# A decoder layer on 8 cores: the last product in two banks of 256 columns, and the right halves of the output scaled by VectorE

## The chip, the cores and the metric

The kernel runs on all 8 cores of one Trainium2 chip, each with its own 256 rows of the sequence, and no core waits for another. A time is the device time of the slowest core in microseconds. The kernel before takes 553.89 us, the median of 3 runs (553.56 to 554.44).

## The reference, cut to what matters

One layer of a decoder with D_MODEL = 1024 and 2048 positions: gated linear attention beside a cross-attention into 256 memory tokens, their output projection, then a squared-ReLU MLP and a final RMSNorm. The change touches only the end of this:

```python
def sq_relu_mlp(h, w_up, w_down):
    u = jax.nn.relu(h @ w_up)
    return (u * u) @ w_down
...
        x = x + jnp.concatenate([y_mix, y_mem.astype(y_mix.dtype)], axis=-1) @ w_out[i]
        x = x + sq_relu_mlp(rms_norm(x, norm_mlp[i]), w_up[i], w_down[i])
    return rms_norm(x, final_norm)

def rms_norm(x, gain):
    x32 = x.astype(jnp.float32)
    y = x32 * lax.rsqrt(jnp.mean(x32 * x32, axis=-1, keepdims=True) + NORM_EPS)
    return (y * gain.astype(jnp.float32)).astype(x.dtype)
```

So the last steps for a row of 1024 values are: add the MLP's product to x, sum the squares over the whole row, take the power -1/2 of the mean, and multiply by that number and by the gain. The number for a row needs the last column of the last product.

## The kernel before, in words

Each core holds its 256 rows as two tiles (t = 0, 1) of 128 rows, one row to a partition. `xres` holds x, `out_rows` the output, `gain_fin` the final gain in all partitions. Columns are handled in halves of 512: j = 0 is the left one, j = 1 the right one.

Every product is made of three matmuls, since each operand is split into a high and a low part (`product`, L1340: high by high, low by high, high by low). Weights come in chunks of 128 x 1024 numbers: a DMA on SyncE's queue brings one, ScalarE writes its high part, VectorE its low part. The program is written by hand as one order of steps for each engine, and semaphores connect them; an engine's instructions run in that order.

The down projection takes 16 pairs of hidden blocks (p = 0 to 15), with a chunk for each j. The four sums, over j and t, stay in four PSUM banks (banks 4 and 5 for the left half of tile 0 and 1, 6 and 7 for the right half) through all p. For p < 15, `down_chunk` does both tiles for one chunk. The last pair, `last_down_chunks` (L1663), goes by tile: left and right of tile 0, then left and right of tile 1, 6 matmuls of 512 columns each, and each bank is passed on as soon as it is complete.

What follows is a chain across engines, for t = 0 and then t = 1:

- VectorE, `mlp_out(j, t)` (L1293): xres = bank x (1 / mean square of the MLP's norm) + xres, 512 columns, one operand in a bank.
- ScalarE, `square` (L699): squares 512 columns of xres and sums them along the row into one column of `ssq`. An activation and a read of its accumulator.
- VectorE, `half_mean_square` (L1306) and `final_mean_square` (L1312): two operations on 128 x 1 numbers that turn the sums of the two halves into the mean square `ms`.
- GpSimd (L677): the power -1/2 of `ms` into `rstd`.
- The gain: GpSimd multiplies the left half of xres by `gain_fin` into `out_rows` (L673), VectorE the right half (`gain`, L1302).
- The scaling by `rstd`: VectorE for the left half (`left_out`, L1319), ScalarE for the right half (`right_out`, L848), both in place in `out_rows`.
- SyncE stores each half (L594 to L598), 256 KB each, in the order left, right of tile 0, then left, right of tile 1, and waits for all four.

Ahead of each of these stands what the engine's own list has before it: VectorE runs `gain` between the two small operations of the mean, and the scaling of tile 0's left half between the two evictions of tile 1.

## Time and profile before

| | |
|---|---|
| median of 3 runs | 553.89 us |
| the profiled execution's own time | 553.57 us |
| its span, slowest core (core 0) | 551.8 us |
| spans of the 8 cores | 550.1 to 551.8 us |
| granted TensorE clock, mean | 0.996 to 0.998 |
| TensorE busy | 543.4 us, 98% |
| VectorE, ScalarE, GpSimd busy | 63%, 54%, 9% |

The span runs from the first to the last instruction of a core; the device time also holds what lies around it. Busy shares are means over the whole span. In the chain of work that ended last, TensorE has 94%. In the timeline, an instruction's start and length are those of the slowest core, and the bracket behind a row says how long the engine was idle and which instruction released it. Instructions of one engine can overlap a little in these records, as the next one starts while the one before drains.

### The profile page before, as it was taken

How to read it: one execution, taken by the hardware profiler on the slowest of the kernel's cores; microseconds unless marked ns; L12 is line 12 of the kernel's file. 1: busy time of each engine (PE TensorE's matmuls, PEld its weight loads, DVE VectorE, ACT ScalarE, POOL GpSimd, SP SyncE). 2: the span in 40 equal slices, each digit the busy share in tenths (PEclk: the TensorE clock that was granted, in tenths of full speed). 3: DMA queues.
4: the chain of work that ended last, by engine and by line, in shares of the span. 5: the costliest groups of instructions: out<-in, count | busy, mean ns of one | idle time of the engine just before them, and what ended most of it. 6: DMA issues, size and time to landing. Idle time of an engine off the chain costs nothing.

```text
span 551.8 us, 9059 instructions; the slowest of 8 cores (550.1 to 551.8 us)
## 1 busy us (share of the span) xinstructions
PE 543.4 (98%) x3510; PEld 495.7 (90%) x3510; DVE 347.7 (63%) x533; ACT 297.9 (54%) x497; POOL 50.7 (9%) x56
## 2 busy tenths in 40 slices
PE   9999999999999999999999999999999999999995
PEld 9999999998888888889889998899998989898983
DVE  4467889899676744446325666567465565555555
ACT  5688987866432423344247644356454454545443
POOL 0011100000124132110001004000000000000002
PEclk9999999999999999999999999999999999999999
DMA  8989374343332311933635167646565555656502
...
DMA packets 25785, 87.82 MB, mean 159 GB/s; under 512 B 3118, under 2 KB 3374, under 8 KB 25488
## 3 DMA queue, kind: packets, MB, share of 16 engines
...
q14 instruction: 13, 0.11, 0.1%
...
## 4 chain that ended last, share of the span: by engine, by line
PE 94%; DMA 2%; ACT 1%; DVE 1%; issue 1%; POOL 0%; POOLq 0%; ACTq 0%
PE banks L1342 28%; PE banks L1347 28%; PE banks L1348 28%; DMA x_rows<-in_hist_rows 2%; PE banks L1495 2%; PE banks L1675 1%; PE banks L1442 1%; PE banks L1430 1%; PE banks L1610 1%; PE banks L1560 1%; PE banks L1588 1%; PE banks L1562 1%; ACT junk L702 1%; PE banks L1419 1%; DVE sums L1018 0%
## 5 line engine op out<-in xcount | busy, mean ns | idle before, releaser
L959 DVE TENSOR_TENSOR w_lo<-raw,w_hi 128x1024 fp32r<-128x1024 f32 (+1 forms) x140 | 173.0, 1242 | 115.1 <-ACT w_hi L683 114.6
L683 ACT ACTIVATE w_hi<-raw 128x1024 fp32r<-128x1024 f32 (+1 forms) x140 | 145.6, 1046 | 129.5 <-PE banks L1342 125.8
L1342 PE MATMUL banks<-m_hi,w_hi 128*128 128x256 f32 x288 | 81.4, 283 | 0.0
L1347 PE MATMUL banks<-m_lo,w_hi 128*128 128x256 f32 x288 | 81.1, 282 | 0.0
L1348 PE MATMUL banks<-m_hi,w_lo 128*128 128x256 f32 x288 | 80.9, 281 | 0.0
L1342 PE MATMUL banks<-wk_hi,w_hi 128*128 128x264 f32 x224 | 64.5, 288 | 0.2 <-ACT g_rows L683 0.2
L1348 PE MATMUL banks<-wk_hi,w_lo 128*128 128x264 f32 x224 | 63.5, 284 | 0.0
L1347 PE MATMUL banks<-wk_lo,w_hi 128*128 128x264 f32 x224 | 63.4, 283 | 0.0
L1347 PEld LDWEIGHTS banks<-m_lo,w_hi 128*128 128x128 f32 x288 | 54.2, 188 | 1.3
L1342 PEld LDWEIGHTS banks<-m_hi,w_hi 128*128 128x128 f32 x288 | 54.2, 188 | 1.2
L1348 PEld LDWEIGHTS banks<-m_hi,w_lo 128*128 128x128 f32 x288 | 54.2, 188 | 0.0
L1342 PE MATMUL banks<-w_hi,u_hi 128*128 128x512 f32 x128 | 50.5, 395 | 0.0
L1348 PE MATMUL banks<-w_hi,u_lo 128*128 128x512 f32 x128 | 50.4, 394 | 0.0
L1347 PE MATMUL banks<-w_lo,u_hi 128*128 128x512 f32 x128 | 50.3, 393 | 0.0
L1342 PE MATMUL banks<-h_hi,w_hi 128*128 128x256 f32 x160 | 45.8, 287 | 0.0
L1347 PE MATMUL banks<-h_lo,w_hi 128*128 128x256 f32 x160 | 45.3, 283 | 0.0
L1348 PE MATMUL banks<-h_hi,w_lo 128*128 128x256 f32 x160 | 45.2, 283 | 0.0
L1342 PE MATMUL banks<-kd_hi,w_hi 128*128 128x512 f32 x112 | 45.1, 402 | 0.0
L1347 PE MATMUL banks<-kd_lo,w_hi 128*128 128x512 f32 x112 | 44.2, 395 | 0.0
L1348 PE MATMUL banks<-kd_hi,w_lo 128*128 128x512 f32 x112 | 44.2, 394 | 0.0
L1342 PEld LDWEIGHTS banks<-wk_hi,w_hi 128*128 128x128 f32 x224 | 42.2, 188 | 0.5 <-issue 0.4
L1347 PEld LDWEIGHTS banks<-wk_lo,w_hi 128*128 128x128 f32 x224 | 42.3, 189 | 0.0
...
## 6 DMA issues: line engine op xcount, KB each, us to landing
...
```

Source lines behind the costliest of these rows:

```text
L683: return nc.scalar.activation(to, source, ACT.Copy, **more)
L702: nc.scalar.activation(junk[:, 0:source.shape[-1]], source, ACT.Square, accum_out=ssq[:, e:e + 1])\
L959: return nc.vector.tensor_tensor(to, a, b, ALU.subtract)
L1342: first = pe.matmul(to, left[0], right[0], start=start, stop=False)
L1347: pe.matmul(to, left[0], right[1], start=False, stop=False)
L1348: return pe.matmul(to, left[1], right[0], start=False, stop=stop)
L1419: last = pe.matmul(bank(name)[:, h % 2 * OWN:(h % 2 + 1) * OWN], w2_parts[:, h * DK:(h + 1) * DK], g_parts[:], start=True, stop=True)
L1430: last = pe.transpose(bank(name)[:, h * P:(h + 1) * P], sums[:, t // 2 % 2, h, t % 2 * P:(t % 2 + 1) * P], ident[:])
L1442: last = pe.transpose(bank(step)[:, n * OWN + t * P:n * OWN + (t + 1) * P], source[:, t, k * P:(k + 1) * P], ident[:])
L1495: last = pe.matmul(bank(name)[:, h % 2 * WIDE:h % 2 * WIDE + cols], keys[:, h, :], queries[:, h, 0:cols], start=True, stop=True)
L1560: pe.matmul(to, attention[:, c, h * P:(h + 1) * P], v[:, c, h * DV:(h + 1) * DV], start=True, stop=False)
L1562: last = pe.matmul(to, q[:, h, c * P:(c + 1) * P], (state_mid if c else state_in)[:, h, :], start=False, stop=True)
```

## The change

- The right half of tile 1 loses its last pair from bank 7. Its sum over p = 0 to 14 is complete one step earlier and is passed on then. The product of p = 15 goes into two banks that held hidden blocks before, 0 and 1, 256 columns each (names `("last", 0)` and `("last", 1)`), and each is passed on when it is complete.
- VectorE adds the first part of that half to xres ahead of its other evictions, and the two pieces of 256 columns behind them (`last_mlp_out`). The mean of tile 1 is made of three sums of squares instead of two: `three_quarters` adds the first piece's.
- VectorE's multiply by the gain is gone. For tile 0, GpSimd multiplies the right half too, and VectorE scales it (`right_out(0)`, a tensor_scalar). For tile 1, VectorE does both with one instruction, xres x rstd x gain (`right_out(1)`, a scalar_tensor_tensor).
- ScalarE scales the left halves (`left_out`), both after all of its squares.
- The stores go right, left, right, left.

```diff
-NORMS = E_FIN + 2 * TILES
+E_LAST = E_FIN + 2 * TILES
+NORMS = E_LAST + 1
+LAST_OUT = (1, TILES - 1)
...
+    if what == "down_last":
+        return [(piece, ("last", piece)) for piece in range(2)]
...
             for t in range(TILES):
-                for j, ready in enumerate((out_left_ready, out_right_ready)):
+                for j, ready in ((1, out_right_ready), (0, out_left_ready)):
                     at = slice(512 * j, 512 * (j + 1))
                     sp.wait_ge(ready, t + 1)
                     sp.dma_start(out[:, t, at], out_rows[:, t, at]).then_inc(out_stored, 16)
...
+                if t == 0:
+                    pool.wait_ge(*read(("down", 1, t)))
+                    nc.gpsimd.tensor_tensor(out_rows[:, t, 512:], xres[:, t, 512:], gain_fin[:, 512:], ALU.mult)\
+                        .then_inc(right_gained, 1)
                 pool.wait_ge(fin_ms_ready, t + 1)
...
-            def right_out(t):
+            def left_out(t):
                 act.wait_ge(rstd_ready, E_FIN - TILES + t + 1)
-                act.wait_ge(right_gained, t + 1)
-                copy(out_rows[:, t, 512:], out_rows[:, t, 512:], scale=rstd[:, E_FIN + t:E_FIN + t + 1])\
-                    .then_inc(out_right_ready, 1)
-
+                act.wait_ge(left_gained, t + 1)
+                copy(out_rows[:, t, 0:512], out_rows[:, t, 0:512], scale=rstd[:, E_FIN + t:E_FIN + t + 1])\
+                    .then_inc(out_left_ready, 1)
...
             for t in range(TILES):
                 for j in range(2):
-                    act.wait_ge(*read(("down", j, t)))
-                    square(E_FIN + 2 * t + j, xres[:, t, 512 * j:512 * (j + 1)])
-                    if t and j == 0:
-                        right_out(t - 1)
-            right_out(TILES - 1)
+                    if (j, t) != LAST_OUT:
+                        act.wait_ge(*read(("down", j, t)))
+                        square(E_FIN + 2 * t + j, xres[:, t, 512 * j:512 * (j + 1)])
+            for piece in range(2):
+                act.wait_ge(*read(("last", piece)))
+                square((E_LAST - 1, E_LAST)[piece], xres[:, TILES - 1, 512 + 256 * piece:768 + 256 * piece])
+            for t in range(TILES):
+                left_out(t)
...
+            def last_mlp_out(piece):
+
+                name, t, at = ("last", piece), TILES - 1, slice(512 + 256 * piece, 768 + 256 * piece)
+                dve.wait_ge(*full(name))
+                emptied(nc.vector.scalar_tensor_tensor(out=xres[:, t, at], in0=bank(name)[:, 0:256],
+                                                       scalar=mlp_inv_ms[:, t:t + 1], in1=xres[:, t, at],
+                                                       op0=ALU.mult, op1=ALU.add), name)
...
-            def gain(t):
-                dve.wait_ge(*read(("down", 1, t)))
-                multiply(out_rows[:, t, 512:], xres[:, t, 512:], gain_fin[:, 512:]).then_inc(right_gained, 1)
...
+            def three_quarters(t):
+                e = E_LAST - 1
+                dve.wait_ge(ssq_ready, e + 1)
+                dve.wait_ge(half_ms_ready, t + 1)
+                nc.vector.scalar_tensor_tensor(out=half_ms[:, t:t + 1], in0=ssq[:, e:e + 1], scalar=1.0 / D,
+                                               in1=half_ms[:, t:t + 1], op0=ALU.mult, op1=ALU.add)\
+                    .then_inc(half_ms_ready, 1)
+
             def final_mean_square(t):
-                at, second = slice(E_FIN + t, E_FIN + t + 1), E_FIN + 2 * t + 1
+                at, second = slice(E_FIN + t, E_FIN + t + 1), E_FIN + 2 * t + 1 + (t == TILES - 1)
                 dve.wait_ge(ssq_ready, second + 1)
-                dve.wait_ge(half_ms_ready, t + 1)
+                dve.wait_ge(half_ms_ready, t + 1 + (t == TILES - 1))
                 nc.vector.scalar_tensor_tensor(out=ms[:, at], in0=ssq[:, second:second + 1], scalar=1.0 / D,
                                                in1=half_ms[:, t:t + 1], op0=ALU.mult, op1=ALU.add).then_inc(fin_ms_ready, 1)
-            def left_out(t):
+            def right_out(t):
+                if t == TILES - 1:
+                    dve.wait_ge(*read(("last", 1)))
+                else:
+                    dve.wait_ge(*read(("down", 1, t)))
                 dve.wait_ge(rstd_ready, E_FIN - TILES + t + 1)
-                dve.wait_ge(left_gained, t + 1)
-                nc.vector.tensor_scalar(out_rows[:, t, 0:512], out_rows[:, t, 0:512], rstd[:, E_FIN + t:E_FIN + t + 1], None,
-                                        ALU.mult).then_inc(out_left_ready, 1)
+                if t == 0:
+                    dve.wait_ge(right_gained, 1)
+                    nc.vector.tensor_scalar(out_rows[:, t, 512:], out_rows[:, t, 512:], rstd[:, E_FIN:E_FIN + 1], None,
+                                            ALU.mult).then_inc(out_right_ready, 1)
+                    return
+                nc.vector.scalar_tensor_tensor(out=out_rows[:, t, 512:], in0=xres[:, t, 512:],
+                                               scalar=rstd[:, E_FIN + t:E_FIN + t + 1], in1=gain_fin[:, 512:],
+                                               op0=ALU.mult, op1=ALU.mult).then_inc(out_right_ready, 1)
...
             dve.wait_ge(gain_fin_loaded, 16)
-            for t in range(TILES):
-                mlp_out(0, t)
-                if t:
-                    left_out(t - 1)
-                mlp_out(1, t)
-                half_mean_square(t)
-                gain(t)
-                final_mean_square(t)
-            left_out(TILES - 1)
+            mlp_out(*LAST_OUT)
+            mlp_out(0, 0)
+            mlp_out(1, 0)
+            half_mean_square(0)
+            mlp_out(0, 1)
+            final_mean_square(0)
+            dve.wait_ge(*read(("down",) + LAST_OUT))
+            last_mlp_out(0)
+            last_mlp_out(1)
+            half_mean_square(1)
+            right_out(0)
+            three_quarters(1)
+            final_mean_square(1)
+            right_out(1)
...
+                    ends = p == UPS // 2 - (2 if (j, t) == LAST_OUT else 1)
                     last = product(bank(name), (u_hi[:, slot, at], u_lo[:, slot, at]), (wh[:, n, :], wl[:, n, :]),
-                                   p == 0 and n == 0, p == UPS // 2 - 1 and n == 1)
+                                   p == 0 and n == 0, ends and n == 1)
...
                 for t in range(TILES):
-                    down_products(p, j, t)
+                    last = down_products(p, j, t)
+                    if p == UPS // 2 - 2 and (j, t) == LAST_OUT:
+                        filled(last, ("down", j, t))
...
                     for j in range(2):
                         if t == 0:
                             wait_chunk(("down", p, j))
-                        filled(down_products(p, j, t), ("down", j, t))
+                        if (j, t) != LAST_OUT:
+                            filled(down_products(p, j, t), ("down", j, t))
+                wh, wl = halves(("down", p, 1), 2)
+                for piece in range(2):
+                    name, cols = ("last", piece), slice(256 * piece, 256 * (piece + 1))
+                    bank_free(pe, name)
+                    for n in range(2):
+                        slot, at = (2 * p + n) % U_RING, slice((TILES - 1) * P, TILES * P)
+                        last = product(bank(name)[:, 0:256], (u_hi[:, slot, at], u_lo[:, slot, at]),
+                                       (wh[:, n, cols], wl[:, n, cols]), n == 0, n == 1)
+                    filled(last, name)
```

The order of the instructions on VectorE, from the first eviction of the down projection on. Before (bank_full4 to bank_full7 say which bank is awaited; L1299 is `mlp_out`, L956 `gain`, L1316 the mean):

```order
L1299 SCALAR_TENSOR_TENSOR xres<-banks,mlp_inv_ms,xres 128x512 [waits ssq_ready,bank_full4,gain_fin_loaded]
L1299 SCALAR_TENSOR_TENSOR xres<-banks,mlp_inv_ms,xres 128x512 [waits ssq_ready,bank_full6]
L1309 TENSOR_SCALAR half_ms<-ssq 128x1 [waits ssq_ready]
L956 TENSOR_TENSOR out_rows<-xres,gain_fin 128x512 [waits bank_read6]
L1316 SCALAR_TENSOR_TENSOR ms<-ssq,half_ms 128x1 [waits half_ms_ready,ssq_ready]
```

and now (L1317 is `mlp_out`, L1338 the mean):

```order
L1317 SCALAR_TENSOR_TENSOR xres<-banks,mlp_inv_ms,xres 128x512 [waits ssq_ready,bank_full7,gain_fin_loaded]
L1317 SCALAR_TENSOR_TENSOR xres<-banks,mlp_inv_ms,xres 128x512 [waits ssq_ready,bank_full4]
L1317 SCALAR_TENSOR_TENSOR xres<-banks,mlp_inv_ms,xres 128x512 [waits ssq_ready,bank_full6]
L1323 TENSOR_SCALAR half_ms<-ssq 128x1 [waits ssq_ready]
L1317 SCALAR_TENSOR_TENSOR xres<-banks,mlp_inv_ms,xres 128x512 [waits ssq_ready,bank_full5]
```

The eviction of bank 7 has moved ahead of bank 4's, and the multiply by the gain is gone from between the small operations of tile 0.

The rest of VectorE's list. Before (L1322 is `left_out`, the scaling):

```order
L1299 SCALAR_TENSOR_TENSOR xres<-banks,mlp_inv_ms,xres 128x512 [waits ssq_ready,bank_full5]
L1322 TENSOR_SCALAR out_rows<-out_rows,rstd 128x512 [waits left_gained,rstd_ready]
L1299 SCALAR_TENSOR_TENSOR xres<-banks,mlp_inv_ms,xres 128x512 [waits ssq_ready,bank_full7]
L1309 TENSOR_SCALAR half_ms<-ssq 128x1 [waits ssq_ready]
L956 TENSOR_TENSOR out_rows<-xres,gain_fin 128x512 [waits bank_read7]
L1316 SCALAR_TENSOR_TENSOR ms<-ssq,half_ms 128x1 [waits half_ms_ready,ssq_ready]
L1322 TENSOR_SCALAR out_rows<-out_rows,rstd 128x512 [waits left_gained,rstd_ready]
```

and now (L1307 is `last_mlp_out`, L1349 and L1352 are `right_out(0)` and `right_out(1)`, L1330 is `three_quarters`):

```order
L1338 SCALAR_TENSOR_TENSOR ms<-ssq,half_ms 128x1 [waits half_ms_ready,ssq_ready]
L1307 SCALAR_TENSOR_TENSOR xres<-banks,mlp_inv_ms,xres 128x256 [waits bank_full0,bank_read7]
L1307 SCALAR_TENSOR_TENSOR xres<-banks,mlp_inv_ms,xres 128x256 [waits bank_full1]
L1323 TENSOR_SCALAR half_ms<-ssq 128x1 [waits ssq_ready]
L1349 TENSOR_SCALAR out_rows<-out_rows,rstd 128x512 [waits right_gained,rstd_ready,bank_read6]
L1330 SCALAR_TENSOR_TENSOR half_ms<-ssq,half_ms 128x1 [waits half_ms_ready,ssq_ready]
L1338 SCALAR_TENSOR_TENSOR ms<-ssq,half_ms 128x1 [waits half_ms_ready,ssq_ready]
L1352 SCALAR_TENSOR_TENSOR out_rows<-xres,rstd,gain_fin 128x512 [waits rstd_ready,bank_read1]
```

The scaling of tile 0 now stands behind both last evictions and ahead of the two operations that end tile 1's mean.

The end of GpSimd's list. Before (L674 is a multiply by the gain, L678 the power):

```order
L644 TENSOR_TENSOR h_lo<-y_rows,h_hi 128x4x128 [waits y_hi_ready] x4
L674 TENSOR_TENSOR out_rows<-xres,gain_fin 128x512 [waits bank_read4,gain_fin_loaded]
L678 TENSOR_TENSOR rstd<-ms,minus_half 128x1 [waits fin_ms_ready]
L674 TENSOR_TENSOR out_rows<-xres,gain_fin 128x512 [waits bank_read5]
L678 TENSOR_TENSOR rstd<-ms,minus_half 128x1 [waits fin_ms_ready]
```

and now (L678 and L682 are multiplies, L686 the power):

```order
L648 TENSOR_TENSOR h_lo<-y_rows,h_hi 128x4x128 [waits y_hi_ready] x4
L678 TENSOR_TENSOR out_rows<-xres,gain_fin 128x512 [waits bank_read4,gain_fin_loaded]
L682 TENSOR_TENSOR out_rows<-xres,gain_fin 128x512 [waits bank_read6]
L686 TENSOR_TENSOR rstd<-ms,minus_half 128x1 [waits fin_ms_ready]
L678 TENSOR_TENSOR out_rows<-xres,gain_fin 128x512 [waits bank_read5]
L686 TENSOR_TENSOR rstd<-ms,minus_half 128x1 [waits fin_ms_ready]
```

A second multiply, for the right half of tile 0 (bank_read6), has come in ahead of tile 0's power.

## Rows read from the trace of the kernel before

**Rows 1.** The page's head and its busy time by engine (busy us, share, instructions).

```profile
span 551.8 us, 9059 instructions; the slowest of 8 cores (550.1 to 551.8 us)
PE 543.4 (98%) x3510; PEld 495.7 (90%) x3510; DVE 347.7 (63%) x533; ACT 297.9 (54%) x497; POOL 50.7 (9%) x56
```

**Rows 2.** Timeline, slowest core: start us, us, engine, line, operation [idle before <-releaser].

```profile
541.83 1.30 POOL L674 TENSOR_TENSOR out_rows<-xres,gain_fin 128x512 f32<-128x512 f32 x1 [196.56 <-DVE xres L1299]
542.26 0.75 DVE L1299 SCALAR_TENSOR_TENSOR xres<-banks,mlp_inv_ms,xres 128x512 f32<-128x512 f32 x1 [0.58 <-PE banks L1348]
543.05 0.69 DVE L956 TENSOR_TENSOR out_rows<-xres,gain_fin 128x512 f32<-128x512 f32 x1
544.05 0.56 POOL L678 TENSOR_TENSOR rstd<-ms,minus_half 128x1 f32<-128x1 f32 x1 [0.92 <-DVE ms L1316]
544.64 0.49 DVE L1322 TENSOR_SCALAR out_rows<-out_rows,rstd 128x512 f32<-128x512 f32 x1
544.72 1.54 POOL L674 TENSOR_TENSOR out_rows<-xres,gain_fin 128x512 f32<-128x512 f32 x1
545.06 0.75 DVE L1299 SCALAR_TENSOR_TENSOR xres<-banks,mlp_inv_ms,xres 128x512 f32<-128x512 f32 x1
545.84 0.97 DVE L956 TENSOR_TENSOR out_rows<-xres,gain_fin 128x512 f32<-128x512 f32 x1
545.91 0.61 ACT L702 ACTIVATE junk<-xres 128x512 bf16<-128x512 f32 x1
546.43 0.19 ACT L702 ACTIVATION_READ_ACCUMULATOR junk<-xres 128x1 f32 x1
546.73 0.15 DVE L1316 SCALAR_TENSOR_TENSOR ms<-ssq,half_ms 128x1 f32<-128x1 f32 x1
546.96 0.57 POOL L678 TENSOR_TENSOR rstd<-ms,minus_half 128x1 f32<-128x1 f32 x1 [0.70 <-DVE ms L1316]
547.56 0.72 ACT L683 ACTIVATE out_rows<-out_rows,rstd 128x512 f32<-128x512 f32 x1 [0.94 <-POOL rstd L678]
547.56 0.49 DVE L1322 TENSOR_SCALAR out_rows<-out_rows,rstd 128x512 f32<-128x512 f32 x1 [0.68 <-POOL rstd L678]
```

**Rows 3.** Timeline of TensorE: a 256-column pair, first and last matmul of bank 7.

```profile
530.56 0.28 PE L1342 MATMUL banks<-m_hi,w_hi 128*128 128x256 f32 x1
530.68 0.28 PE L1347 MATMUL banks<-m_lo,w_hi 128*128 128x256 f32 x1
543.45 0.40 PE L1342 MATMUL banks<-w_hi,u_hi 128*128 128x512 f32 x1
544.62 0.40 PE L1348 MATMUL banks<-w_hi,u_lo 128*128 128x512 f32 x1
```

**Rows 4.** Timeline of SyncE's queue at the last two stores.

```profile
548.08 0.81 SPq L598 DMA_DIRECT2D out<-out_rows  x2
```

**Rows 5.** Windows: busy us of each engine, granted clock, DMA share, GB/s.

```profile
548.90:550.60 1.70, 0.00 (x0) 0.00 (x0) 0.00 (x0) 0.00 (x0) 0.00 (x0) 0.68 0.99 308
```

**Rows 6.** Timeline of GpSimd and VectorE where a copy meets a multiply.

```profile
180.85 1.48 POOL L630 TENSOR_TENSOR queries<-q,query_dec 128x384 f32<-128x384 f32 x1 [5.56 <-ACT query_dec L781]
181.42 1.07 DVE L1106 COPY queries<-q 128x256 f32<-128x256 f32 x1
```

**Rows 7.** Groups of instructions by line and form: count | busy us, mean ns | idle.

```profile
L972 DVE SCALAR_TENSOR_TENSOR m_lo<-banks,gains,m_hi 128x256 fp32r<-128x256 f32 x16 | 6.7, 476 | 1.4 <-ACT m_hi L683 1.4
L972 DVE SCALAR_TENSOR_TENSOR wk_lo<-first_raw,gain_mix,wk_hi 128x528 fp32r<-128x528 f32 x8 | 6.1, 769 | 1.9 <-ACT wk_hi L683 1.9
L683 ACT ACTIVATE u_hi<-u_square 128x256 fp32r<-128x256 f32 x32 | 13.1, 410 | 2.5 <-DVE u_square L956 2.5
L644 POOL TENSOR_TENSOR h_lo<-y_rows,h_hi 128x512 fp32r<-128x512 f32 x4 | 7.3, 1843 | 44.1 <-ACT h_hi L683 44.1
```

**Rows 8.** Timeline of VectorE: one small operation waits for the one before.

```profile
448.47 0.16 DVE L977 TENSOR_SCALAR ms<-ssq 128x1 f32<-128x1 f32 x1 [0.58 <-ACT junk L702]
448.66 0.16 DVE L1291 RECIPROCAL mlp_inv_ms<-ms 128x1 f32<-128x1 f32 x1
```

## The prediction

> **What bounds the kernel now.** I read the busy shares first. TensorE is busy for 543.4 us of a span of 551.8 us [rows 1], so time moves if its work moves, or if what stands before its first or behind its last matmul moves. The reader should then ask where the edit lies: every row that it changes stands behind the last weight chunk, so the place is the tail. The timeline of the slowest core shows it. The last matmul starts at 544.62 and lasts 0.40, so TensorE ends at 545.02 [rows 3], and 6.8 us of the span follow. They are one chain [rows 2]: VectorE adds the last bank into xres (545.06, 0.75 us); ScalarE squares it (545.91 to the end of the accumulator read at 546.62); VectorE forms the mean (546.73); GpSimd raises it to -1/2 (546.96, 0.57 us, ready at 547.53); ScalarE and VectorE scale the last two halves (both start at 547.56; 0.49 and 0.72 us); SyncE issues two stores back to back, done at 548.89 [rows 4]; their 524 KB flow in 548.9 to 550.6 at 308 GB/s [rows 5]; the span closes at 551.8. The profiled execution took 553.57 us, so 1.77 us lie outside the span; the median shown is 553.89, 0.32 us above. All of this is small: 0.2% of the time, about what a measurement of this kernel can tell from no change, is 1.1 us.
>
> **TensorE's half.** Six matmuls of 512 columns become twelve of 256, and the accumulation in bank 7 stops one chunk earlier. 512 columns advance by (544.62 - 543.45) / 5 = 0.234 us each, 256 columns by 0.12 us (530.56 to 530.68) [rows 3]: 6 x 0.234 = 1.40 against 12 x 0.117 = 1.40 (I take 0.117, half of the 512 step; the row pair rounds to 0.12). So TensorE still ends at 545.02, and the first half is full at about 543.45 + 5 x 0.117 + 0.28 = 544.32. Cost 0. The row pair has the same twelve-loads-for-twelve-matmuls pattern as the new code, so I bound it by 12 x (0.12 - 0.117), under 0.05 us; a stall from the two added bank waits is excluded, as those banks were last used for hidden units read long before.
>
> **VectorE's early eviction.** Bank 7 without its last chunk is full 24 steps before 545.02, at about 539.4. The first of the four old evictions can't start before 540.83 (18 steps before the end), and one eviction lasts 0.75 us [rows 2], so it is hidden, and nothing queued behind it is late. Cost 0.
>
> **The last eviction and square.** Two evictions of 256 columns take the place of one of 512. A scalar_tensor_tensor from a bank with 256 columns lasts 0.476 us [rows 7]. The first half runs from about 544.55 to 545.03, the second from 545.06 to 545.54, 0.27 us earlier than before. ScalarE squares in order: half (0, 1) of xres now leaves VectorE at about 543.66 + 0.75 = 544.41, its square ends at 545.18; a 256-column pass lasts 0.41 us against 0.61 for 512 [rows 2, 7], so the first piece is summed at 545.7 and the last at about 546.26, against 546.62. Taken alone that brings the last mean from 546.73 to about 546.3: 0.44 us won, 0.11 of it because VectorE's old multiply, which ended at 546.81, no longer stands ahead of it.
>
> **GpSimd.** Its queue was multiply, power, multiply, power; it becomes multiply, multiply, power, multiply, power. The first multiply runs 541.83 to 543.13 (1.30 us). The added one finds its input ready (the eviction at 542.26 ends at 543.01) and runs 543.13 to 544.43, if it costs the same 1.30. The first power follows VectorE's mean at 544.41 by 0.23 us (as 546.73 to 546.96), runs 544.64 to 545.20, and the multiply for the second tile's left half, which began at 544.72, now begins at about 545.2 and holds GpSimd to 546.5 [rows 2]. By itself this is still in time for the last power. As bounds for a multiply I have 1.30 and, for the same size in another stage, a mean of 1.84 [rows 7]; I take 1.30, since the row beside an eviction from a bank shows it.
>
> **VectorE's new scaling and who holds it up.** This is the term that decides. right_out(0) is a tensor_scalar from SBUF to SBUF, and now stands in VectorE's queue ahead of the two small operations that make the last mean. It can start at about 545.57, in the middle of GpSimd's 545.2 to 546.5. What happens then? The rows show that these two engines don't overlap on such operands. GpSimd's second multiply started at 544.72, 0.08 behind a VectorE tensor_scalar (544.64, 0.49), and lasted 1.54 instead of 1.30: it lost the 0.24 that the other still had. VectorE's multiply started at 545.84 and lasted 0.97 instead of 0.69: GpSimd ended at 546.26, 0.42 later, and the multiply got going about 0.14 before that end [rows 2]. A VectorE copy of 256 columns that met a GpSimd multiply (180.85, 1.48) lasted 1.07 us [rows 6]. The eviction at 545.06, with one operand in a bank, lay wholly inside a GpSimd multiply and kept its 0.75 [rows 2]. So right_out(0) gets going at 546.5 - 0.14 = 546.36 and ends at 546.85. Behind it stand three_quarters (546.77, as small operations start 0.08 before the end of a large one) and final_mean_square, which waits for it: 0.19 us later, as for the dependent pair at 448.47 and 448.66 [rows 8]. The last mean starts at 546.96, against 546.73: 0.23 us late instead of 0.44 early. The power is ready at 547.76 instead of 547.53.
>
> The Trainium skill, in "SBUF — State Buffer", section "Who interferes with whom", has the rule that VectorE and GpSimd share one port pair, that a tensor_scalar in the two-port mode takes it for its whole length, that an instruction with two SBUF inputs contends with a GpSimd read, and that whichever came first blocks the other. By that rule right_out(0) waits, and the sum is the one below; if it held no lock, the sum would be that of the first rival. The 1.54, 0.97, 1.07 and 0.75 us above agree with it.
>
> **The last scaling and the stores.** right_out(1) is now one scalar_tensor_tensor of 512 columns with two tensors from SBUF. Its nearest row is 0.769 us for 528 columns, so I take 0.75, against 0.49 for the tensor_scalar it replaces [rows 2, 7]. ScalarE's copy stays at 0.72. Before, the first of the two stores could be issued at 547.56 + 0.49 + 0.03 = 548.08 [rows 4]; now at 547.79 + 0.75 + 0.03 = 548.57. That is 0.23 from the power and 0.26 from the longer instruction: 0.49 us. The second store follows the first in either kernel. The first tile's two stores also move later, to about 546.88 and 547.27 (ScalarE's copy of its left half now comes after all squares). Their bytes need some 1.7 us, as those of the last pair do [rows 5], from about 0.85 us after the issue, so until about 549.5, just when the last pair's would start (549.4). I take 0, with 0.3 as the other end.
>
> **Sum.** TensorE 0, early eviction 0, faster last half -0.44, overtaken by the wait for GpSimd +0.67, longer scaling +0.26, stores 0: +0.49 us. On the profiled time that is 554.06; on the median, which the comparison uses, 553.89 + 0.49 = **554.4 us**, a slowdown of 0.09%, within what can't be told from no change. The bounds of the terms (scaling 0 to 0.3 longer, stores 0 to 0.3, multiply 1.2 to 1.5) give 554.0 to 554.9 for this case.
>
> **Rivals.**
> A. VectorE's scaling isn't held up. Then three_quarters starts at 545.98 and the last mean at 546.29; GpSimd's multiply ends at 546.5, so the power starts at about 546.6 and is ready at 547.17, first store at 547.98: -0.1 us, 553.8. For it speaks only that the tensor_scalar, as the later of the two, is itself nowhere in these rows; against it the copy's 1.07. Chance 0.2.
> B. Slower beyond the bound: GpSimd's multiplies run at the other stage's mean of 1.84 [rows 7]. Two of them stand in series ahead of VectorE's scaling, so each 0.54 counts twice: +1.08, with the sum +1.57, 555.5. It needs 0.6 more over the two, that is multiplies above 1.6 each. For it speaks that the queue now has no slack; against it that beside the added multiply VectorE only evicts banks, which left 1.30 alone. Chance 0.06.
> C. Stores pile up: the first pair is issued so late that the last pair's bytes queue behind it, +0.3 on top of the sum, 554.7. Chance 0.14; it shares the forecast's sign and size.
>
> The forecast itself has 0.6. No case reaches 1.1 us faster: even with the last power at 547.17 the longer scaling takes most back. I leave 0.05 for a measurement that strays down, and 0.1 for slower, B and straying up; 0.85 for within 0.2%. The range is 553.5 to 555.2: A with 0.3 of scatter below (the runs shown spread over 0.9), the forecast and C with the same above, and it leaves out most of B.
>
> **What would show it.** In the changed profile: twelve 256-column matmuls and the same 0.04 from TensorE's end to the last eviction; an eviction on bank 7 near 539.5; two GpSimd multiplies in a row, about 1.3 each; the tensor_scalar recorded with about 1.3 us instead of 0.49 and ending just behind GpSimd's third multiply; the last mean 1.94 us after TensorE's end instead of 1.71; a last VectorE instruction of 0.75. A tensor_scalar of 0.49 that starts inside the multiply makes A right. Multiplies above 1.6 us make B. A gap between the last issue and the span's end above 3.0 us makes C. The prediction is wrong if the last issue comes earlier after TensorE's end than before, or if anything ahead of 539 us moved.

## The result, and the profile after

After takes 555.38 us (median of 20 runs, 554.26 at the lowest), before 553.92 (20 runs on the same chip). These medians differ by 1.46 us. Some executions, in which the cores of one die show a lower granted clock and the time is 3% to 13% longer, are left out of the ratios and of the mean spans from here on. The ratio is 1.0021, 95% interval 1.0014 to 1.0027: the kernel is slower by 1.16 us, between 0.8 and 1.5. The prediction had 554.4, at +0.49, and put 0.85 on a change of less than 0.2%. Set on the 553.89 that it started from, the ratio makes 555.05, just inside its range of 553.5 to 555.2; the median itself, 555.38, is just outside. Direction and tail mechanism came out as worked; the size is more than twice the forecast, and the rest of this document is about the part that was missed.

The head of the page of after and its busy times [rows 1]:

```profile
span 553.3 us, 9078 instructions; the slowest of 8 cores (551.2 to 553.3 us)
PE 543.3 (98%) x3516; PEld 494.7 (89%) x3516; DVE 347.6 (63%) x534; ACT 298.2 (54%) x499; POOL 51.5 (9%) x57
```

TensorE is busy for as long as before, and the span is 1.5 us longer. The timeline of the slowest core, core 3, answers to [rows 2 to 4]:

```profile
539.84 0.75 DVE L1317 SCALAR_TENSOR_TENSOR xres<-banks,mlp_inv_ms,xres 128x512 f32<-128x512 f32 x1 [0.24 <-PE banks L1384]
543.41 1.29 POOL L682 TENSOR_TENSOR out_rows<-xres,gain_fin 128x512 f32<-128x512 f32 x1
544.65 0.15 DVE L1338 SCALAR_TENSOR_TENSOR ms<-ssq,half_ms 128x1 f32<-128x1 f32 x1
545.07 0.28 PE L1384 MATMUL banks<-w_hi,u_lo 128*128 128x256 f32 x1
545.41 1.26 POOL L678 TENSOR_TENSOR out_rows<-xres,gain_fin 128x512 f32<-128x512 f32 x1
545.79 0.14 DVE L1323 TENSOR_SCALAR half_ms<-ssq 128x1 f32<-128x1 f32 x1
545.85 1.10 DVE L1349 TENSOR_SCALAR out_rows<-out_rows,rstd 128x512 f32<-128x512 f32 x1
546.51 0.19 ACT L710 ACTIVATION_READ_ACCUMULATOR junk<-xres 128x1 f32 x1
546.87 0.15 DVE L1330 SCALAR_TENSOR_TENSOR half_ms<-ssq,half_ms 128x1 f32<-128x1 f32 x1
547.13 0.16 DVE L1338 SCALAR_TENSOR_TENSOR ms<-ssq,half_ms 128x1 f32<-128x1 f32 x1
547.37 0.56 POOL L686 TENSOR_TENSOR rstd<-ms,minus_half 128x1 f32<-128x1 f32 x1 [0.70 <-DVE ms L1338]
547.97 0.72 ACT L691 ACTIVATE out_rows<-out_rows,rstd 128x512 f32<-128x512 f32 x1 [0.66 <-POOL rstd L686]
548.05 0.75 DVE L1352 SCALAR_TENSOR_TENSOR out_rows<-xres,rstd,gain_fin 128x512 f32<-128x512 f32 x1 [0.76 <-POOL rstd L686]
548.83 0.81 SPq L602 DMA_DIRECT2D out<-out_rows  x2
```

The early eviction is there (539.84), and so are GpSimd's two multiplies in a row (the second at 543.41, 1.29). VectorE's scaling of the first tile starts at 545.85, inside GpSimd's third multiply, is recorded with 1.10 us for an instruction that took 0.49 before [rows 2], and ends 0.28 behind the multiply's end at 546.67. ScalarE's last sum was there at 546.70, yet the last mean starts only at 547.13, since VectorE's queue stood behind the held scaling. The last scaling takes 0.75.

The windows behind it answer to [rows 5] (busy us of PE, its loads, VectorE, ScalarE, GpSimd; granted clock; DMA share; GB/s):

```profile
548.00:549.00 1.00, 0.00 (x0) 0.00 (x0) 0.75 (x1) 0.69 (x1) 0.00 (x0) 0.95 1.20 281
549.00:550.00 1.00, 0.00 (x0) 0.00 (x0) 0.00 (x0) 0.00 (x0) 0.00 (x0) 0.50 0.95 203
550.00:551.00 1.00, 0.00 (x0) 0.00 (x0) 0.00 (x0) 0.00 (x0) 0.00 (x0) 0.50 1.08 287
551.00:552.00 1.00, 0.00 (x0) 0.00 (x0) 0.00 (x0) 0.00 (x0) 0.00 (x0) 0.50 0.81 180
552.00:553.30 1.30, 0.00 (x0) 0.00 (x0) 0.00 (x0) 0.00 (x0) 0.00 (x0) 0.50 0.08 27
```

The four stores now flow as one heap from 548 to 552. Before, the first tile's bytes were gone when the last tile's came, as this window of its core 0 shows:

```profile
548.00:548.50 0.50, 0.00 (x0) 0.00 (x0) 0.05 (x1) 0.28 (x1) 0.00 (x0) 1.00 0.00 0
```

On the core of after the span ends 3.66 us behind the last issue (553.3 - 549.64), against 2.91 before (551.8 - 548.89).

One core is a poor witness: between two cores of one execution the distance from the last issue to the span's end differs by up to 1.35 us. So the two kernels are compared below by means over the eight cores. All columns but the first are read from TensorE's end; "mean" is the start of VectorE's last mean.

| mean of 8 cores, profiled execution | TensorE's end | mean | power ready | last issue ends | last issue to span's end |
|---|---|---|---|---|---|
| before | 544.06 | +1.70 | +2.49 | +3.85 | 3.08 |
| after | 544.43 | +1.78 | +2.58 | +4.29 | 3.33 |
| difference | +0.37 | +0.08 | +0.09 | +0.44 | +0.25 |

The difference has three parts: 0.44 in the tail that the prediction is about, 0.25 behind the last issue, and 0.37 ahead of TensorE's end, where the prediction said that nothing would move. The first repeats to 0.01 us between kernels with the same tail (after, e4 and e5); the other two come from one execution of each and had to be tested.

### The profile page after: what moved, and what is told of

Its sections match the earlier page's. It is cut to its first block, busy times and chain, and to the rows that moved or that the text cites. A ratio compares the mean times of both kernels' runs of the same rounds, so it can differ in the third digit from the quotient of the medians.

```text
span 553.3 us, 9078 instructions; the slowest of 8 cores (551.2 to 553.3 us)
## 1 busy us (share of the span) xinstructions
PE 543.3 (98%) x3516; PEld 494.7 (89%) x3516; DVE 347.6 (63%) x534; ACT 298.2 (54%) x499; POOL 51.5 (9%) x57
## 3 DMA queue, kind: packets, MB, share of 16 engines
HBM read 86.20 MB, written 1.05 MB: 158 GB/s over the span
## 4 chain that ended last, share of the span: by engine, by line
PE 93%; DMA 3%; ACT 2%; issue 1%; POOL 0%; DVE 0%; SPq 0%; POOLq 0%; ACTq 0%; DVEq 0%
PE banks L1378 28%; PE banks L1383 28%; PE banks L1384 28%; DMA x_rows<-in_hist_rows 2%; PE banks L1531 2%; DMA first_raw<-in_key_weights 1%; PE banks L1478 1%; ACT junk L710 1%; PE banks L1466 1%; PE banks L1646 1%; PE banks L1624 1%; PE banks L1598 1%; PE banks L1596 1%; PE banks L1455 1%; PE banks L1656 0%
## 5 line engine op out<-in xcount | busy, mean ns | idle before, releaser
L1383 PE MATMUL banks<-w_lo,u_hi 128*128 128x512 f32 (+1 forms) x130 | 50.9, 392 | 0.0
L1384 PE MATMUL banks<-w_hi,u_lo 128*128 128x512 f32 (+1 forms) x130 | 50.9, 391 | 0.0
L1378 PE MATMUL banks<-w_hi,u_hi 128*128 128x512 f32 (+1 forms) x130 | 50.9, 391 | 0.0
```

What stands on the lines that cost most here:

```text
L1378: first = pe.matmul(to, left[0], right[0], start=start, stop=False)
L1383: pe.matmul(to, left[0], right[1], start=False, stop=False)
L1384: return pe.matmul(to, left[1], right[0], start=False, stop=stop)
```

## The experiments

Times are medians, beside before on the same chip. Where a time is too coarse I give the **mean span**: the mean of the eight cores' spans, averaged over the runs of a kernel, with its standard error. Before has 551.40 ± 0.05 on the chip of e1 to e4 and 551.38 ± 0.06 on that of e9 to e12; after has 552.08 ± 0.05 on its chip. For before on that chip only the times are on record. Their median over the runs counted is 553.9 us there, against 554.3 and 554.2 on the other two chips, so before's mean span on after's chip was probably 0.3 to 0.4 lower than 551.4, and a difference to after's 552.08 mixes kernel and chip. On the chip of e5 to e8 the granted clock was lower (0.97 to 0.99 against 0.995 to 0.998) and the mean span of before 555.44 ± 0.11, so those four are judged by their traces rather than by a few tenths of their times.

### e1: before, with the first tile's stores late

```
+                    if t == 0:
+                        sp.wait_ge(fin_ms_ready, TILES)
```

> The kernel before, with one wait more: SyncE holds the two stores of tile 0 until the second tile's mean is formed, so they are issued about 1.9 and 2.3 us after TensorE's end instead of 0.1 and 1.0, near where the changed kernel issues them (1.63 and later). All engines' work and both last stores keep their places. Theory S (the first pair's bytes stand in front of the last pair's): the issues still end 3.85 us after TensorE's end, but the span closes 0.25 to 0.8 us later after them, and the time rises by 0.3 to 0.9 us against before. Theory W (the late end of the changed kernel comes from the engines alone, and what stretched between the last issue and the end was that one execution): issue to end stays at the 3.08 us that the 8 cores of before show on average, and the time is the same within 0.2 us.

Measured: 555.29 us against 554.7, ratio 1.0009 (0.9996 to 1.0021); the mean span is 552.17 ± 0.09, 0.77 above before. The issues run from +1.92 to +3.86 us behind TensorE's end: the last one where before has it (+3.85). From it to the span's end it is 3.75 us, against 3.08. Core 0, its queue and its windows:

```profile
546.99 1.94 SPq L600 DMA_DIRECT2D out<-out_rows  x4
548.00:549.00 1.00, 0.00 (x0) 0.00 (x0) 0.07 (x1) 0.31 (x1) 0.00 (x0) 1.00 1.19 246
549.00:550.00 1.00, 0.00 (x0) 0.00 (x0) 0.00 (x0) 0.00 (x0) 0.00 (x0) 1.00 1.01 281
550.00:551.00 1.00, 0.00 (x0) 0.00 (x0) 0.00 (x0) 0.00 (x0) 0.00 (x0) 0.50 1.02 352
551.00:552.00 1.00, 0.00 (x0) 0.00 (x0) 0.00 (x0) 0.00 (x0) 0.00 (x0) 0.50 0.33 111
```

The last pair's bytes wait for the first pair's: at a DMA share (the figure behind the clock) of 1.0 to 1.2 the 1.05 MB take from 548 to some 551.4, where the last pair ended at 550.6 [rows 5]. Nothing else was changed, so late first stores cost 0.7 us when they begin 1.94 us ahead of the end of the last issue. In after it is 2.66 us (+1.63 to +4.29), and what that costs is the question of e2.

### e2: after, without the first tile's stores

It leaves out the stores of tile 0.

```
-                    sp.dma_start(out[:, t, at], out_rows[:, t, at]).then_inc(out_stored, 16)
-            sp.wait_ge(out_stored, 2 * 16 * TILES)
+                    if t:
+                        sp.dma_start(out[:, t, at], out_rows[:, t, at]).then_inc(out_stored, 16)
+            sp.wait_ge(out_stored, 2 * 16)
```

> The changed kernel without the two stores of tile 0 (that half of the output isn't written). Theory S: the issues of the last pair still end 4.3 us after TensorE's end, but issue to end falls from the 3.33 us mean of the changed kernel to 3.1 or less, on every core below 3.5, and the time falls 0.3 to 0.9 us against the changed kernel, so it lies 0.3 to 0.8 us above before. Theory W: issue to end stays at 3.3, and the time stays 1.2 us above before.

Measured: 555.27 us, ratio 1.0013 (0.9997 to 1.0030), mean span 551.98 ± 0.09. The tail is after's (mean +1.78, power +2.58), and without first stores the last issue ends at +4.36. From there to the span's end it is 2.84 us. Set beside after's 3.33 that looks like half a microsecond of queueing, but the figure of one execution doesn't bear it: e4 and e9 below, with the very stores of after, have 2.84 and 3.03. The mean over many runs is the better witness. Take from each kernel's loss in the mean span the delay of its last issue: e2 keeps 0.58 - 0.51 = 0.07, and e4, on the same chip and with after's tail, 0.77 - 0.44 = 0.33. The difference, 0.26 ± 0.1, is the estimate of what the first tile's stores cost; after's own 0.69 - 0.44 = 0.25 agrees but is taken between chips. That stores can collide is shown by e1 more plainly than by this.

### e3: after, with VectorE's scaling of the first tile behind the last mean

```
-            right_out(0)
             three_quarters(1)
             final_mean_square(1)
+            right_out(0)
```

> The changed kernel with right_out(0) moved behind the two small operations that make the second tile's mean. Theory L (VectorE operations with two tensors in SBUF or in the fast form wait for a GpSimd multiply): three_quarters itself has two inputs in SBUF and is held until GpSimd's multiply drains, about 0.2 to 0.3 us longer than its 0.15, and the last mean starts about 1.4 to 1.5 us after TensorE's end instead of 1.78; the issues end about 3.95 instead of 4.29, and the time falls 0.2 to 0.4 us against the changed kernel. If the small operations aren't held, the mean starts at 1.25 and GpSimd's own multiply, which ends at 1.4, sets the power. If instead the order on VectorE doesn't matter (the mean waits for ScalarE's squares), it stays at 1.7 to 1.8.

Measured: 556.31 us, ratio 1.0018 (1.0002 to 1.0035), mean span 552.57 ± 0.10, the slowest of its group. The timeline of core 2, whose granted clock in the profiled execution was 0.996, shows why moving the scaling helped so little:

```profile
546.25 1.26 POOL L678 TENSOR_TENSOR out_rows<-xres,gain_fin 128x512 f32<-128x512 f32 x1
546.98 0.56 DVE L1330 SCALAR_TENSOR_TENSOR half_ms<-ssq,half_ms 128x1 f32<-128x1 f32 x1 [0.19 <-ACT junk L710]
547.65 0.16 DVE L1338 SCALAR_TENSOR_TENSOR ms<-ssq,half_ms 128x1 f32<-128x1 f32 x1
547.78 0.49 DVE L1349 TENSOR_SCALAR out_rows<-out_rows,rstd 128x512 f32<-128x512 f32 x1
547.88 0.81 POOL L686 TENSOR_TENSOR rstd<-ms,minus_half 128x1 f32<-128x1 f32 x1 [0.36 <-DVE ms L1338]
```

The small operation with two tensors from SBUF is held by GpSimd's multiply just as a large one is: 0.56 us in place of 0.15, to the multiply's end (547.51). The mean wins some 0.3 us (+1.45 instead of +1.78), and then GpSimd's power meets the scaling that now runs behind the mean and takes 0.81 in place of 0.56, so that the power wins 0.10 (+2.49) and the last issue 0.08 (+4.21, where I had expected 3.95). The contention is not removed by the order, only passed on. The Trainium skill, in "SBUF — State Buffer", section "Who interferes with whom", says that a VectorE instruction with two SBUF inputs contends with a GpSimd instruction that reads SBUF, that one with a single SBUF input outside the two-port modes does not, and that the order of issue decides who waits. The trace agrees at this size too: 0.56 for the one, and 0.14 for the half mean (one input) at 545.79 in after, in the middle of a multiply.

That leaves the time open: 1.17 us above before in the mean span, with the last issue only 0.36 later. The move also delays the first tile's stores, whose issue now starts at +2.10, 2.11 us ahead of the end of the last one. By the reckoning of e2 the rest is 1.17 - 0.36 = 0.81 ± 0.1, the size of e1's 0.77 at 1.94 us and not of e4's 0.33 at 2.66. So queueing stores fit as what took the gain away; no run tests it in this kernel by itself.

### e4: after, with the first tile's right half multiplied on VectorE again

```
-                if t == 0:
-                    pool.wait_ge(*read(("down", 1, t)))
-                    nc.gpsimd.tensor_tensor(out_rows[:, t, 512:], xres[:, t, 512:], gain_fin[:, 512:], ALU.mult)\
-                        .then_inc(right_gained, 1)
...
+            dve.wait_ge(*read(("down", 1, 0)))
+            multiply(out_rows[:, 0, 512:], xres[:, 0, 512:], gain_fin[:, 512:]).then_inc(right_gained, 1)
```

> The changed kernel with the gain multiply of tile 0's right half given back to VectorE, in the idle stretch between the evictions (1, 0) and (0, 1). GpSimd then has multiply, power, multiply, power as before. Theory L: GpSimd's multiply of tile 1 starts 0.3 us before TensorE's end instead of 0.1 after, ends near +1.0, so VectorE's scaling of tile 0 is released near +0.9 and ends near +1.35; the last mean starts at +1.45 instead of +1.78, the first store goes out at +1.4 instead of +1.63, the issues end near +4.0, and the time falls 0.2 to 0.5 us against the changed kernel. If GpSimd's added multiply weren't what counts, the mean would stay at +1.78.

Measured: 555.37 us, ratio 1.0012 (0.9997 to 1.0026), mean span 552.17 ± 0.05, 0.77 above before. The tail is after's to 0.01 us: mean +1.78, power +2.58, last issue +4.29. I had reckoned without VectorE's own queue. GpSimd is free earlier, but its power waits for the first tile's mean, and that still stands behind the eviction of half (0, 1); so the third multiply begins when it did. In this order the added multiply on GpSimd costs nothing.

### e8: e4, with the first tile's mean ahead of that eviction

```
-            mlp_out(0, 1)
             final_mean_square(0)
+            mlp_out(0, 1)
```

> The changed kernel with the gain multiply of tile 0's right half on VectorE and, this time, the mean of tile 0 formed ahead of the eviction (0, 1), as before did. With the gain alone moved, nothing changed (mean at +1.78), since GpSimd's power waited for that mean, which VectorE formed at -0.69, behind the eviction. Theory L: now the mean is formed at -1.2, the power ends at -0.4, GpSimd's multiply of tile 1 runs -0.3 to +1.0, VectorE's scaling of tile 0 is released near +0.85 and ends at +1.32, and the last mean starts at +1.45 to +1.6 (ScalarE's squares, 0.2 later as the eviction is, are then last); the first store goes out near +1.35, the issues end at 4.0 to 4.1, and the mean span is 0.2 to 0.4 below the changed kernel. If the lock isn't what holds the mean, it stays at +1.78 or rises by the 0.2 of the later squares.

Measured: 562.99 us against 560.56, ratio 1.0030 (1.0007 to 1.0054), mean span 556.52 ± 0.19 (after there: 556.53). The diff is against e4. Core 0, where TensorE ends at 545.93:

```profile
545.61 1.26 POOL L678 TENSOR_TENSOR out_rows<-xres,gain_fin 128x512 f32<-128x512 f32 x1
546.44 0.72 DVE L1345 TENSOR_SCALAR out_rows<-out_rows,rstd 128x512 f32<-128x512 f32 x1
547.52 0.16 DVE L1334 SCALAR_TENSOR_TENSOR ms<-ssq,half_ms 128x1 f32<-128x1 f32 x1 [0.29 <-ACT junk L706]
```

The scaling is recorded with 0.72 instead of 1.10, and VectorE now waits for ScalarE's sum (the 0.29) rather than ScalarE for VectorE. That measures the wait. In e8 ScalarE's last sum is there at +1.57 and the mean starts 0.03 behind it, at +1.60; in after the sum is there at +1.35 and the mean starts only at +1.78. So the wait for GpSimd costs after 1.78 - 1.35 - 0.03 = 0.40 us. E8 wins 0.19 of it (last issue +4.10 instead of +4.29), since its last eviction of a whole half, and with it ScalarE's squares, comes 0.2 later. Gain and mean were moved together on top of e4, so what the earlier mean would give with the multiply left on GpSimd is not tested. No time shows the 0.19 on this chip.

### e7: after, with the last scaling as a tensor_scalar

It leaves out the gain of the right half of the second tile.

```
-                nc.vector.scalar_tensor_tensor(out=out_rows[:, t, 512:], in0=xres[:, t, 512:],
-                                               scalar=rstd[:, E_FIN + t:E_FIN + t + 1], in1=gain_fin[:, 512:],
-                                               op0=ALU.mult, op1=ALU.mult).then_inc(out_right_ready, 1)
+                nc.vector.tensor_scalar(out_rows[:, t, 512:], xres[:, t, 512:], rstd[:, E_FIN + t:E_FIN + t + 1], None,
+                                        ALU.mult).then_inc(out_right_ready, 1)
```

> The changed kernel, its last VectorE instruction a tensor_scalar (xres x rstd) instead of the scalar_tensor_tensor with the gain as a second tensor; the gain is left out of the right half of tile 1. Theory T (the longer form is worth 0.26 us of the tail): the instruction lasts 0.49 instead of 0.75, the issues end at 4.03 to 4.05 instead of 4.29 after TensorE's end, and the mean span falls 0.2 to 0.3. If ScalarE's copy of the left half, which lasts 0.72 and starts at the same time, sets the stores, the issues end at 4.2 to 4.29 and nothing is won.

Measured: 562.71 us against 560.56, ratio 1.0033 (1.0011 to 1.0055), mean span 556.88 ± 0.16. Core 5:

```profile
549.69 0.49 DVE L1352 TENSOR_SCALAR out_rows<-xres,rstd 128x512 f32<-128x512 f32 x1 [0.75 <-POOL rstd L686]
```

0.49 for 0.75, and the last issue at +4.03 for +4.29: the term +0.26 is read off exactly. The mean span did not follow; it came out higher by 0.35 ± 0.24, which at this chip's scatter is no finding.

### e6: before, with the second half's two banks alone

The diff is that of the change without its moves of the output's work: the twelve matmuls, the two evictions and squares, and the three-step mean; VectorE keeps both multiplies and scales the left halves, ScalarE the right, the first tile's ahead of its last squares.

> The kernel before with the first part of the change alone: the last product in two banks of 256 columns, evicted and squared in two pieces, the mean from three sums. The gain multiplies, both scalings and the stores stay as before: VectorE still scales tile 0's left half and multiplies tile 1's right half by the gain. Theory Q (the halves only help an engine that isn't waiting for something else): VectorE's tensor_scalar of tile 0 runs into the time of the first piece's eviction, the second is evicted at +0.5 to +1.0 after TensorE's end, ScalarE has right_out(0) and both squares in a row, and the last mean starts at +1.8 to +2.0 instead of 1.70: issues end at 3.95 to 4.15, 0.1 to 0.3 us more than before. Rival H (half the columns, half the time behind the last matmul): the mean starts at +1.35 to +1.45 and the issues end 0.3 us earlier.

Measured: 562.24 us against 560.56, ratio 1.0024 (1.0002 to 1.0045), mean span 556.52 ± 0.17. The mean comes at +2.02, the power at +2.82, the last issue at +4.18. So the two banks by themselves made the tail slower by 0.33 us, not faster by 0.44. Core 4, where TensorE ends at 546.17:

```profile
546.46 0.71 ACT L687 ACTIVATE out_rows<-out_rows,rstd 128x512 f32<-128x512 f32 x1
547.98 0.18 ACT L706 ACTIVATION_READ_ACCUMULATOR junk<-xres 128x1 f32 x1
548.19 0.16 DVE L1340 SCALAR_TENSOR_TENSOR ms<-ssq,half_ms 128x1 f32<-128x1 f32 x1 [0.17 <-ACT junk L706]
```

On all eight cores the last mean waits for ScalarE's last sum, which is there at +1.99 instead of +1.60: ScalarE has the scaling of the first tile's right half (0.71 us) and then two passes in a row in front of it, as the expectation had it. VectorE's multiply ends at +1.79; with the two small steps behind it, 0.26 us apart in after, the mean could not have come before about +1.97 either (an estimate from these rows). So the halves gain nothing until both are out of the way: ScalarE's scaling, which the change puts behind the squares, and VectorE's multiply, which it takes away. The mean span rose by 1.08 ± 0.20, much more than the tail's 0.33, though the first tile's stores leave as early as before's (+0.13).

### e5: after, repeated beside e6 to e8

```
(no edit)
```

> The changed kernel, unedited, beside before on one chip. The tail of both is now known from one execution each; what isn't is how much of the 1.2 us lies there. If all of it is the tail (+0.44 until the issues end, +0.25 behind them), the mean span over the 8 cores of the undisturbed runs is 0.7 us above that of before, and the time 0.7 above. If the rest of the kernel also became slower, both are 1.2 above.

Measured: 562.25 us against 560.56, ratio 1.0028 (1.0005 to 1.0052), mean span +1.09 ± 0.21. The loss of the first comparison came back, on another chip. The 1.09 is nearer to the 1.2 that I had put on a loss elsewhere as well than to the 0.7 of the tail alone, and within two standard errors of both. The tail's offsets are those of after within 0.01, and the last issue is followed by 2.85 us in the mean of the eight cores, one more sign that the 3.33 of after's profile is not fixed to its code.

### What was left: the 0.37 ahead of TensorE's end

Counting TensorE's records in the traces showed a difference too regular to be scatter. From its 2500th record to its 3400th (about 382 to 523 us, the MLP, where the change has no line) **every** core of before and e1 takes 140.67 us, and every core of after and e2 to e8 takes 141.00. From the 200th to the 2500th it is the other way round: 354.0 (median core) in before and e1, 353.65 in after. What these kernels differ by at that place is an address. The square of one more piece needs one more column in three small tables (ssq, ms, rstd): 25 floats, which rounded to 32 bytes take 128 bytes a table instead of 96. Everything laid out behind them moves by 96 bytes: the base, the address within a partition of the first large tensor behind them (`kd_hi`), goes from 84,224 to 84,320. E6, which has the old moves of the output but the new column, has 141.00 too. Three kernels tested that, all by this edit:

```
-        sb("to_64_bytes", [P, 8])
+        sb("to_64_bytes", [P, 16])
```

**e9: after, 32 bytes further (base 84,352).**

> After, with 32 bytes more of padding ahead of the tensors that lie behind the norms, so that they stand again at a multiple of 64 bytes, as before, and not at 32 beside one. Nothing else differs. The norms grew by one column in after, and rounding made that a shift of all later tensors by 96 bytes. Theory (address): the MLP stretch, TensorE's records 2500 to 3400, lasts 140.67 us on every core as in before, not 141.00 as in after; records 200 to 2500 take 354.0, not 353.65. The tail stays that of after: last mean 1.78 us behind TensorE's end, last issue 4.29. The ratio to before is then that of the tail alone, +0.4 to +0.7 us. Rival (the code or the waits of after do it): 141.00 and 353.65 stay, and with them the whole of the loss, +1.1 us.

**e10: before, 32 bytes further (base 84,256).**

> Before, with 32 bytes more of padding at the same place, so that the tensors behind the norms stand at 32 beside a multiple of 64 bytes, as in after. Nothing else differs. Theory (address): the MLP stretch lasts 141.00 us on every core, records 200 to 2500 take 353.65, and TensorE's end comes 0.0 to 0.4 us later with before's own tail (last mean 1.70 behind it, last issue 3.85). Rival: 140.67 and 354.0, and the time of before within 0.2 us.

**e12: e8, 32 bytes further (base 84,352).**

> The kernel e8 (after, with the first tile's right half multiplied on VectorE and its mean made ahead of the eviction of half (0, 1)), with the padding of e9. Theory: e8's tail (last mean 1.59 us behind TensorE's end, last issue 4.10) and the MLP stretch of before (140.67), so the loss against before is that of the tail alone: 0.2 to 0.4 us, against 1.1 in e8. Rival (addresses do nothing): the loss of e8 again, 1.0 us or more.

| base | kernels | records 200 to 2500, median core | records 2500 to 3400 | time, ratio to before |
|---|---|---|---|---|
| 84,224 | before, e1, e11 | 354.0 | 140.67 | 1 |
| 84,256 | e10 | 354.35 | 140.67 | 554.97 us, 1.0012 (1.0003 to 1.0022) |
| 84,320 | after, e2, e4 | 353.65 to 353.75 | 141.00 | 555.38 us, 1.0021 (1.0014 to 1.0027) (after) |
| 84,352 | e9 | 352.0 | 140.50 | 553.03 us, 0.9966 (0.9951 to 0.9981) |
| 84,352 | e12 | 352.2 | 140.50 | 552.59 us, 0.9969 (0.9957 to 0.9980) |

Before took 554.4 us on the chip of e9 to e12. That addresses matter is shown, and by more than I looked for: 32 bytes of padding take about 2.8 us off after (mean span 549.29 ± 0.13 for 552.08 on another chip), which makes it faster than before on one chip (551.38). That the rule is "a multiple of 64 bytes", as I had it, is refuted twice: e10 kept 140.67, and e9 did not return to before's figures but to quicker ones. The tail of e9 is after's (mean +1.76, last issue +4.26), that of e12 is e8's (+1.62, +4.11). The parts of e9 add up: -2.0 and -0.17 in the two stretches, -0.23 from the 3400th record to TensorE's end and +0.41 in the tail make -2.0 against before, where the mean span has -2.09. Where the time sits is shown by TensorE's groups, here core 1 of before, e10, after and e9, from 141 to 260 us for the first two rows of each and from 382 to 523 us for the third (count | busy us, mean ns | idle):

```profile
L1342 PE MATMUL banks<-kd_hi,w_hi 128*128 128x512 f32 x95 | 38.1, 402 | 0.0
L1347 PE MATMUL banks<-kd_lo,w_hi 128*128 128x512 f32 x95 | 37.5, 395 | 0.0
L1348 PE MATMUL banks<-w_hi,u_lo 128*128 128x512 f32 x100 | 39.4, 394 | 0.0
```

```profile
L1342 PE MATMUL banks<-kd_hi,w_hi 128*128 128x512 f32 x96 | 38.8, 404 | 0.0
L1347 PE MATMUL banks<-kd_lo,w_hi 128*128 128x512 f32 x96 | 38.1, 396 | 0.0
L1348 PE MATMUL banks<-w_hi,u_lo 128*128 128x512 f32 x100 | 39.6, 396 | 0.0
```

```profile
L1378 PE MATMUL banks<-kd_hi,w_hi 128*128 128x512 f32 x95 | 38.2, 402 | 0.0
L1383 PE MATMUL banks<-kd_lo,w_hi 128*128 128x512 f32 x96 | 38.0, 395 | 0.0
L1384 PE MATMUL banks<-w_hi,u_lo 128*128 128x512 f32 x100 | 39.5, 395 | 0.0
```

```profile
L1378 PE MATMUL banks<-kd_hi,w_hi 128*128 128x512 f32 x97 | 38.5, 397 | 0.0
L1383 PE MATMUL banks<-kd_lo,w_hi 128*128 128x512 f32 x98 | 38.2, 389 | 0.0
L1384 PE MATMUL banks<-w_hi,u_lo 128*128 128x512 f32 x100 | 38.9, 389 | 0.0
```

Same instruction, same shape, same clock (1.00 in these windows), no idle time, and 5 to 6 ns less for one matmul in e9. The starts of these matmuls are closer by the same 5 to 6 ns (227 ns instead of 233 for those on kd_lo), so it is their pace. Some 288 of them (95 to 98 of each of three kinds) make 1.4 to 1.7 us of the 1.65 that lie between 353.65 and 352.0. By stages the sign changes: the 256-column matmuls on m_hi and m_lo took 282 ns in before, 280 in e10 and 283 in e9. Why the address matters, and by which rule, no run here tells: the shift moves what all engines and transfers read and write behind the base, not TensorE's operands alone.

### e11: before, with the last power made by ScalarE

ScalarE forms it behind its last square; GpSimd's last power and VectorE's last mean are gone (their lines and the waits are left out here). One line more, ahead of the final squares, preloads the function table.

```
+            nc.scalar.preload_act_table_set("natural_log_exp_and_others")
...
+            nc.scalar.activation(ms[:, E_FIN + last:E_FIN + last + 1], ssq[:, e:e + 1], ACT.Ln, scale=1.0 / D,
+                                 bias=half_ms[:, last:last + 1]).then_inc(fin_ms_ready, 1)
...
+            nc.scalar.activation(rstd[:, E_FIN + last:E_FIN + last + 1], ms[:, E_FIN + last:E_FIN + last + 1], ACT.Exp,
+                                 scale=-0.5).then_inc(rstd_ready, 1)
```

> Before, with the second tile's last mean and its power made by ScalarE (Ln with scale 1/D and the half mean as bias, then Exp with scale -0.5) right behind its last square, in place of VectorE's mean and GpSimd's power. It takes the wait for VectorE's multiply and two passages between engines out of the chain. Theory: power ready about 2.2 us behind TensorE's end instead of 2.49, last issue at 3.55 instead of 3.85, and the time 0.2 to 0.3 us less than before. Rival: the two functions cost as much as what they replace (each near ScalarE's smallest pass), or VectorE's multiply ends as late as the power, and the last issue stays at 3.8 to 3.9.

Measured: 554.06 us against 554.4, ratio 0.9993 (0.9984 to 1.0003); mean span 551.04 ± 0.05 for 551.38 ± 0.06. Core 3, where TensorE ends at 544.34:

```profile
545.75 0.19 ACT L703 ACTIVATION_READ_ACCUMULATOR junk<-xres 128x1 f32 x1
545.97 0.30 ACT L948 ACTIVATE ms<-ssq,half_ms 128x1 f32<-128x1 f32 x1
546.30 0.20 ACT L951 ACTIVATE rstd<-ms 128x1 f32<-128x1 f32 x1
546.54 0.49 DVE L1332 TENSOR_SCALAR out_rows<-out_rows,rstd 128x512 f32<-128x512 f32 x1 [0.42 <-ACT rstd L951]
```

The power is ready at +2.16 instead of +2.49 and the last issue ends at +3.52 instead of +3.85. The mean span falls by 0.34 ± 0.08, all of it the tail. So what is won in the tail arrives at the end one for one, when the first tile's stores stay early; the ratio of times alone can't tell it from no change.

## Why the prediction was right and where it was wrong

**TensorE's half: right.** Twelve matmuls of 0.12, and 0.04 us from TensorE's end to the start of the last eviction: nothing is lost there; busy time is equal to 0.1 us [rows 1, 3].

**Early eviction: right.** It ran at 539.84, 5.51 us ahead of TensorE's end where the prediction had about 5.6, and delayed nothing.

**GpSimd: right.** 1.29 and 1.29 for the two in a row, against the 1.30 taken; rival B, above 1.6 each, is out, and e4 shows that the added multiply costs nothing in this order.

**Faster last half, -0.44, and the wait for GpSimd, +0.67: right in kind, both over-sized.** ScalarE's last sum is there at +1.35, where the prediction had it at +1.24, so without the wait the mean would start at +1.38: -0.32 against before's +1.70. The wait then costs 0.40 (e8). The last mean came +0.08 behind before's place, not +0.23. Of the 0.15, the third multiply started and ended earlier than I had it (it ends 1.32 us behind TensorE's end, I had 1.48), the held scaling got going 0.21 instead of 0.14 ahead of the multiply's end, and against these the pair of small operations took 0.26 instead of 0.19. Rival A, no hold-up, is refuted by the record of 1.10. E6 adds what I had not separated: the two banks give nothing as long as ScalarE's scaling stands ahead of its last squares and VectorE's multiply ahead of the mean.

**Longer last scaling, +0.26: right,** exact in e7. A term that I had not listed stands beside it: VectorE starts 0.08 us later behind the power than ScalarE does (548.05 and 547.97), where they started together before [rows 2]. It is there in e7 too (549.69), so it doesn't hang on the instruction's form; its cause stays open. Together, 0.09 + 0.08 + 0.26 = 0.43: the last issue moved by 0.44 where the forecast had 0.49.

**Stores, taken as 0: probably under-sized, by 0.2 to 0.3.** The step that has the first pair's bytes flow until about 549.5, just when the last pair's would start, left no slack and still chose the end 0. E1 shows the mechanism at 1.94 us of distance (0.67 in the trace, 0.77 in the mean span). At after's 2.66 the pair e4 and e2 gives 0.26 ± 0.1. On the chip of e5 to e8 the stores can't be told: e6, with early first stores, keeps 1.08 - 0.33 = 0.75 and e5, with late ones, 1.09 - 0.44 = 0.65, each ± 0.2. The sign that I named for rival C, more than 3.0 us from the last issue to the span's end, was badly chosen: it is met by before itself (3.08) and missed by e4 (2.84), so it tells nothing in a single profile.

**Anything ahead of 539 us: wrong.** This was named as what would refute the prediction, and it happened: the sum held no term for the layout. In after the effects of the address nearly cancel (-0.35 and +0.33, and 0.06 behind the 3400th record), so its net part at this granted clock is about 0. The +0.37 in TensorE's end is then mostly the start: at its 200th record TensorE stands at 28.18 in after and 27.87 in before, and at 27.98 to 28.40 in e9 to e12 whatever the code. That part is the scatter of an execution.

So 0.44 us lie in the tail, read in the trace of every core, and probably 0.2 to 0.3 in the stores. How much is left depends on the comparison. E4, with after's tail and stores, lost 0.77 ± 0.07 in the mean span beside before, and these two parts nearly fill it. After itself lost 1.09 ± 0.21 on the chip of e5, and in the first comparison 1.16 (0.8 to 1.5) in time; the 0.69 between the mean spans is taken between chips and is probably too small by 0.3 to 0.4. The remaining 0.4 or so stays open. E6 shares it without late stores, and what e6 shares with after is the two banks and the base of 84,320; no run on that chip separates them. The result lies above the times of every case but B, though B's mechanism is refuted, and the 0.85 on a change within 0.2% was too sure: a term of 0.2 for the stores, with none of it on the other side, would have put the forecast at 554.6.
